# A decoder block on 8 cores: attention by a running product along the keys, other work dealt between its chunks of scores

**Profile.** The page is one execution under the profiler, slowest core; times in us unless marked ns, Lnnn a source line. Parts: engine busy times, 40 slices in busy tenths (PEclk is TensorE's granted clock), DMA queues, the critical chain, the costliest instruction groups (busy, mean ns, idle before and its releaser), DMA issues.

```text
span 2262.4 us, 30457 instructions; the slowest of 8 cores (2239.2 to 2262.4 us)
## 1 busy us (share of the span) xinstructions
PE 1845.2 (82%) x9864; PEld 798.8 (35%) x9864; DVE 816.8 (36%) x1197; ACT 1239.3 (55%) x1832; POOL 161.2 (7%) x227
## 2 busy tenths in 40 slices
PE   2999983468787878787878765899958989989998
PEld 2444431233333333333333321344423434434443
DVE  4588884633232323232323221222332223232212
ACT  6423213569899989888888998122133415233211
POOL 1000000001010101010100000011001100000000
PEclk9999996679999999999999999899979999999999
DMA  7212106013030303030302000644357634244241
GB/s 180 20 10 20 10 1 61 1 15 43 1 43 1 43 1 43 1 43 1 43 1 29 1 1 26 59 38 38 57 158 194 179 130 149 94 150 149 92 145 42
DMA packets 119432, 130.62 MB, mean 58 GB/s; under 512 B 77408, under 2 KB 102112, under 8 KB 111600
## 3 DMA queue, kind: packets, MB, share of 16 engines
q0 software_dynamic: 111472, 101.20, 24.3%
q1 hardware_dynamic: 7808, 27.48, 3.8%
HBM read 158.55 MB, written 22.02 MB: 80 GB/s over the span
## 4 chain that ended last, share of the span: by engine, by line
PE 65%; ACT 15%; issue 8%; DVE 6%; DMA 5%; ACTq 0%; DVEq 0%; POOL 0%; SPq 0%; POOLq 0%
PE pp L1081 10%; PE pp L1138 7%; PE pp L1121 6%; PE pp L1125 6%; ACT at L659 5%; PE pp L980 5%; PE pp L961 5%; PE pp L1042 4%; ACT et L646 4%; PE pp L1047 3%; PE pp L1031 3%; PE pp L1060 3%; ACT spt L651 3%; PE pp L1035 2%; PE pp L1097 2%
## 5 line engine op out<-in xcount | busy, mean ns | idle before, releaser
L852 DVE TENSOR_TENSOR St<-St,spt 128x1024 bf16<-128x1024 bf16 (+2 forms) x320 | 180.6, 564 | 622.0 <-PE pp L1047 529.6
L651 ACT ACTIVATE spt<-et 128x1024 bf16<-128x1024 f32 (+4 forms) x352 | 307.4, 873 | 32.8 <-ACT et L646 0.8
L646 ACT ACTIVATE et<-pp 128x1024 f32<-128x1024 f32 (+4 forms) x352 | 293.8, 835 | 51.5 <-PE pp L1035 37.4
L659 ACT ACTIVATE at<-pp 128x1024 bf16<-128x1024 f32 (+4 forms) x352 | 289.8, 823 | 7.5 <-PE pp L1047 7.2
L1042 PE MATMUL pp<-spt,negtri 128*128 128x512 bf16 (+4 forms) x704 | 180.5, 337 | 132.1 <-ACT spt L651 131.8
L980 PE MATMUL pp<-uT,wq 128*128 128x512 bf16 (+1 forms) x576 | 143.8, 370 | 64.2 <-DVE qp L777 28.4
L702 ACT ACTIVATE sl<-pp 128x512 f32<-128x512 f32 x88 | 52.2, 598 | 238.4 <-PE pp L1121 231.4
L760 DVE SCALAR_TENSOR_TENSOR ydve<-ubf,dwT,ydve 128x512 f32<-128x512 bf16 x224 | 168.3, 751 | 23.3
L1121 PE MATMUL pp<-u2T,wsl 128*128 128x512 bf16 x704 | 167.9, 382 | 10.7 <-DVE hT L904 7.5
L1047 PE MATMUL pp<-St,negones 128*128 128x512 bf16 (+3 forms) x640 | 174.0, 354 | 0.0
L1125 PE MATMUL pp<-u2T,wsl 128*128 128x512 bf16 x704 | 167.6, 381 | 0.0
(11 more groups left out here) (115 smaller groups left out, 1989.6 us busy)
## 6 DMA issues: line engine op xcount, KB each, us to landing
wsl<-wffin_bf POOLq DMA_DIRECT2D x44, 1024.0 KB, 6.0
wsl<-wo_bf POOLq DMA_DIRECT2D x16, 1024.0 KB, 6.6
wffin_bf<-w_ffn_in POOLq DMA_DIRECT2D x22, 512.0 KB, 8.3
xt<-x SPq DMA_DIRECT2D x16, 512.0 KB, 5.0
h<-x SPq DMA_DIRECT2D x16, 512.0 KB, 7.0
out<-tmpA SPq DMA_DIRECT2D x16, 512.0 KB, 2.7
wq<-w_in POOLq DMA_DIRECT2D x24, 256.0 KB, 14.6
wfo<-w_ffn_out POOLq DMA_DIRECT2D x11, 512.0 KB, 8.6
```

The lines of the kernel that those rows point to most:

```text
L646: e.activation(out=et[n % 3][:np_, :, cs:512], in_=ppv(z)[:np_, :, cs:512], func=AF.Exp).then_inc(et_done, 1)
L651: e.activation(out=spt[n % 4][:np_, :, cs:512], in_=et[n % 3][:np_, :, cs:512], func=AF.Ln, bias=1.0).then_inc(sp_done, 1)
L659: e.activation(out=at[n % 4][:np_, :, cs:512], in_=ppv(z)[:np_, :, cs:512], func=AF.Exp).then_inc(at_done, 1)
```

**Timings so far.**

| what | value |
|---|---|
| time, median of 3 runs (lowest, highest) | 2264.58 us (2257.79, 2348.67) |
| profiled execution: its time | 2264.0 us |
| its span, slowest core (fastest core) | 2262.4 us (2239.2 us) |
| busy PE / DVE / ACT / POOL | 82% / 36% / 55% / 7% |
| loads of weights on PE (overlap) | 35% |
| mean granted TensorE clock | 0.953 |
| DMA: moved, mean rate | 130.62 MB, 58 GB/s |

**Computes.**

```python
u = rms_norm(h, pre_mix_g); p = u @ w_in            # p_glu (2048), q, k, v (1024 each), gates (2048)
a, gate = split(p_glu); c = a * sigmoid(gate)
y = depthwise_conv(c, dw_w, width=31, causal) + dw_b
y_conv = silu(layer_norm(y)) @ w_conv_out
# stick-breaking attention, for each head; mask: key s < query t
z  = q @ k.T / 8
sp = where(mask, softplus(z), 0)
r  = cumsum(sp, axis=keys, reverse=True)
a  = exp(where(mask, z - r, -inf))
y_attn = (a @ v) @ w_attn_out
mix = (sigmoid(gates_c + b) * y_conv + sigmoid(gates_a + b) * y_attn) @ w_o
h = h + rms_norm(mix, post_mix_g)
a, b = split(rms_norm(h, pre_ffn_g) @ w_ffn_in)
h = h + rms_norm((silu(a) * b) @ w_ffn_out, post_ffn_g)
```

**Modification.** The attention is turned round: queries lie on the partitions and keys run along the free axis. With omega = sigmoid(-z/8) and beta = sigmoid(z/8) the weight of a key is beta of that key times the product of omega over all newer keys. A unit is one pair of heads and 128 queries (128 units, 16 to 2064 keys in each). For each of its 352 chunks of up to 512 keys of two heads TensorE makes the scores and ScalarE takes two sigmoids, one of them into float32; VectorE then runs a reversed product scan over all keys of the unit, one head at a time, and multiplies by beta. The SP queue transposes the weights by DMA (SBUF to SBUF), and TensorE multiplies by v for two units at a time. Norm tiles, projections, the gated linear unit, the convolution (all 31 taps on TensorE, with 64x64 diagonals), layer norm, gates and the product with w_conv_out are pieces that a planner deals between the chunks; all of them share three PSUM banks. What no longer has room in SBUF (convolution output, gates, half of the mix, attention output) goes to HBM and comes back. The product with w_attn_out and the gated sum are left for the end, two of its four groups beside the last attention units and two beside the first norms of the feed-forward part. Reciprocal roots are an addition and a pow on GpSimd instead of Ln and Exp on ScalarE. The slabs of feed-forward weights have three buffers instead of two and are loaded by the SP queue.

The core of the diff:

```diff
+def make_units():
+    units = []
+    for p in range(NP):
+        for m in (range(8) if p == 0 else PAIR_ORDER):
+            units += [(p, 2 * m), (p, 2 * m + 1)]
+    return units
+def nkeys(u):
+    return NM + 128 * (UNITS[u][1] + 1)
+def make_plan():
+    ...
+    for u in range(NU):
+        ch = chunks(u)
+        ...
+        if u:
+            plan.append(("SC", u - 1, 0))
+        ...
+        for c in range(len(ch)):
+            n6 = len(pend6)
+            plan.append(("Z", u, c))
+            for _ in range(n6):
+                flush6()
+            ...
+            part = el[len(el) * c // len(ch):len(el) * (c + 1) // len(ch)]
+            for x in part:
+                emit(x)
+            if c == (len(ch) - 1) // 2 and u:
+                plan.append(("SC", u - 1, 1))
+                ...
+        if u:
+            plan += [("MU", u - 1, 0), ("MU", u - 1, 1)]
+        ...
+        if u >= 4 and u % 2 == 0:
+            ...
+            plan.append(("AV", u // 2 - 2))
+            yv.append(u // 2 - 2)
 # TensorE
-                    for hh in range(2):     # s3: subtract the sum over newer keys
-                        ins = e.matmul(ppv(z)[:np_, hh, cs:512], negtri[:np_, :np_], spt[n % 4][:np_, hh, cs:512], start=False, ...)
-                    ...
-                            ins = e.matmul(ppv(z)[:np_, hh, cs:512], negones[:, :np_], St[par][:, hh, cs:512], start=False, ...)
+                    if n >= 2:
+                        e.wait_ge(be_done, n - 1)
+                    for h in range(2):
+                        ins = e.matmul(ppv(n % 2)[:, h, 0:w], qp[p % 2][64 * h:64 * h + 64, 128 * i:128 * i + 128],
+                                       kp[p % 2][64 * h:64 * h + 64, off:off + w], start=True, stop=True)
+                elif kind == "AV":
+                    ...
+                        for h in range(2):
+                            ins = e.matmul(bank(4)[64 * h:64 * h + 64, c0:256], vp[p % 2][:, kb, 64 * h:64 * h + 64],
+                                           aT[k % 2][:, kb, h, c0:256], ...)
+                    elif jk == "cv":
+                        for j in range(4 * piece, min(4 * piece + 4, CW)):
+                            for half in range(2):
+                                for tb in range(2):
+                                    t0 = 1024 * hf + 512 * tb + j
+                                    ins = e.matmul(bank(6 + half)[64 * tb:64 * tb + 64, :], Dg[c % 2][64 * half:64 * half + 64, j, :],
+                                                   ubf[c % 2][64 * half:64 * half + 64, t0:t0 + 512], ...)
 # ScalarE
-                    e.activation(out=et[...], in_=ppv(z)[...], func=AF.Exp)
-                    e.activation(out=spt[...], in_=et[...], func=AF.Ln, bias=1.0)
-                    e.activation(out=at[...], in_=ppv(z)[...], func=AF.Exp)
+                    e.activation(out=om[s][:, :, b + off:b + off + w], in_=ppv(n % 2)[:, :, 0:w], func=AF.Sigmoid, scale=-0.125)
+                    e.activation(out=be[s][:, :, b + off:b + off + w], in_=ppv(n % 2)[:, :, 0:w], func=AF.Sigmoid, scale=0.125)
 # VectorE
-                        e.tensor_tensor(out=St[par][...], in0=St[par][...], in1=spt[n % 4][...], op=ALU.add)
+                if kind == "SC":
+                    ...
+                    e.tensor_tensor_scan(out=aw[u % 3][:, h, E - 1:(b - 1 if b else None):-1], data0=om[u % 2][:, h, E:b:-1],
+                                         data1=ones1[:, 0:1].to_broadcast([128, n]), initial=1.0, op0=ALU.mult, op1=ALU.mult)
+                elif kind == "MU":
+                    ...
+                    e.tensor_tensor(out=aw[u % 3][:, h, b:E], in0=aw[u % 3][:, h, b:E], in1=be[u % 2][:, h, b:E], op=ALU.mult)
 # SP queue
+                elif it[0] == "MU":
+                    ...
+                    e.dma_start_transpose(out=aT[k % 2][:, 0:i + 2, h, cs:cs + 128],
+                                          in_=aw[u % 3][:, h, b:E + 112]).then_inc(tr[u % 3], 16)
 # GpSimd
+            def reciprocal_root(tile, src, eps, shape, signal, done):
+                e.tensor_scalar(out=tile, in0=src, scalar1=eps, scalar2=None, op0=ALU.add)
+                e.tensor_tensor(out=tile, in0=tile, in1=nhalf[:shape[0], 0:1].to_broadcast(shape), op=ALU.pow)
```

More of the change, by code:

```diff
@@ L55 @@
[L55 to L69, removed]
@@ L72, in conv_plan @@
[L72 to L86, removed]
-    plan = []
[L89 to L107, removed]
@@ new lines, in make_units, with chunks @@
+def make_units():
[4 more added lines that the diff above has]
+    return units
+UNITS = make_units()
+NU = len(UNITS)
+def nkeys(u):
+    return NM + 128 * (UNITS[u][1] + 1)
+def chunks(u):
+    n16 = nkeys(u) // 16
+    m = -(-n16 // 32)
+    out, a = [], 0
+    for c in range(m):
+        w = n16 // m + (1 if c < n16 % m else 0)
+        out.append((16 * a, 16 * w))
+        a += w
+    return out
@@ new lines, in job_pieces, with piece_cost, proj_jobs, pieces_of @@
+def job_pieces(job):
+    k = job[0]
+    if k == "nt" or (k in ("pk", "gg", "gla") and job[2] == 0) or (k == "pv" and job[2] == 4):
+        return 1
+    return {"cv": 8, "ls": 4}.get(k, 2)
+def piece_cost(job, k):
+    return {"nt": 0.6, "pv": 1.1, "cv": 0.95, "ls": 0.5}.get(job[0], 0.88)
+def proj_jobs(p):
+    return [("pq", p, g) for g in range(4)] + [("pk", p, cg) for cg in range(5)] + [("pv", p, vg) for vg in range(5)]
+def pieces_of(job):
+    return [("P", job, k) for k in range(job_pieces(job))]
@@ new lines, in elem_cost, with conv_script, glu, gates @@
+def elem_cost(el):
+    if el[0] == "P":
+        return piece_cost(el[1], el[2])
+    return {"LC": 0.5, "LQ": 0.5, "LS": 0.15, "GAP": 2.0}.get(el[0], 0.0)
+def conv_script():
+    s = [("WL", 0), ("WL", 1), ("DG", 0), ("DG", 1)]
+    def glu(c):
+        out = []
+        for cg in range(5):
+            out += pieces_of(("gg", c, cg)) + pieces_of(("gla", c, cg))
+        if c + 2 < KC:
+            out.append(("WL", c + 2))
+        return out
+    ga = [("ga", f, g) for f in range(KC) for g in range(4)]
+    def gates(n):
+        out = []
+        for _ in range(min(n, len(ga))):
+            job = ga.pop(0)
+            out += pieces_of(job)
+            if job[2] == 3 and job[1] + 2 < KC:
+                out.append(("GL", job[1] + 2))
+        return out
+    s += glu(0)
+    for c in range(KC):
+        if c == 2:
+            s += [("GL", 0), ("GL", 1)]
+        nxt = glu(c + 1) if c + 1 < KC else []
+        half = sum(job_pieces((k, 0, cg)) for cg in range(3) for k in ("gg", "gla"))
+        s += nxt[:half]
+        s += pieces_of(("cv", c, 0))
+        if c >= 3:
+            s += gates(3)
+        s += nxt[half:]
+        s += pieces_of(("cv", c, 1))
+        if c + 2 < KC:
+            s.append(("DG", c + 2))
+        if c >= 3:
+            s += gates(3 if c < KC - 1 else 32)
+    return s
@@ new lines, in ln_script, with stage1, silu @@
+def ln_script():
+    def stage1(G):
+        return ([("LC", G, 0), ("LC", G, 1)], [("P", ("ls", G), 0), ("P", ("ls", G), 1)], [("LQ", G, 0), ("LQ", G, 1)],
+                [("P", ("ls", G), 2), ("P", ("ls", G), 3), ("LT", G)])
+    def silu(G):
+        return [("LS", G, c) for c in range(KC)]
+    s = [("LL", 0), ("LL", 1)] + [("RL", n) for n in range(3)] + [("GAP",), ("GAP",)]
+    for G in (0, 1):
+        for st in stage1(G):
+            s += st + [("GAP",)]
+    n_ring = 3
+    for g in range(4):
+        s += silu(2 * g) + silu(2 * g + 1)
+        if g < 3:
+            s += [("LL", 2 * g + 2), ("LL", 2 * g + 3)]
+        for b in range(4):
+            st = stage1(2 * g + 2 + b // 2) if g < 3 else ([], [], [], [])
+            jobs = [("gc", g, 2 * b), ("gc", g, 2 * b + 1), ("co", g, 2 * b), ("co", g, 2 * b + 1)]
+            if b % 2:
+                s += st[1] + st[2]
+            for i, job in enumerate(jobs):
+                if i == 2:
+                    s += st[3] if b % 2 else st[0]
+                s += pieces_of(job)
+                if n_ring < 64:
+                    s.append(("RL", n_ring))
+                    n_ring += 1
+    return s
@@ new lines, in make_plan, with flush6, flush5, flush_for @@
+def make_plan():
+    plan = []
+    pend6, pend5 = [], []
+    def flush6():
+        job = pend6.pop(0)
+        plan.append(("E6", job))
+        if job[0] == "cv":
+            plan.append(("YS", job))
+        elif job[0] == "ga":
+            plan.append(("GS", job))
+        elif job[0] == "pv" and job[2] == 4 and 0 < job[1] + 1 < NP:
+            plan.append(("WQ", job[1] + 1))
+    def flush5():
+        job = pend5.pop(0)
+        mate = {"gla": "gg", "co": "gc"}.get(job[0])
+        while mate and (mate,) + job[1:] in pend6:
+            flush6()
+        plan.append(("E5", job))
+        if job[0] == "ls":
+            plan.append(("LP", job[1]))
+        if job[0] == "co":
+            plan.append(("TS", job))
+    def flush_for(kinds, p):
+        while any(j[0] in kinds and j[1] == p for j in pend6):
```

(345 more changed lines are left out.)

1286 lines of the change are left out of this document (601 added, 685 removed).

**After the run.** The kernel now needs 9.8% more time.

| | before | after |
|---|---|---|
| median of the runs | 2263.11 us | 2484.59 us |
| ratio, 95% interval | | 1.098 (1.094 to 1.102) |
| span of the profiled execution, slowest core | 2262.4 us | 2483.3 us |
| busy PE / DVE / ACT / POOL | 82 / 36 / 55 / 7% | 64 / 45 / 38 / 26% |
| mean granted TensorE clock | 0.953 | 0.818 |

What follows compares the result with a forecast made beforehand. The prediction took ScalarE (850 us), VectorE (about 930) and TensorE (about 900) to bound the loop together at 1,100 us. With 40 to fill, 20 to drain, 50 of mixing and 590 of feed-forward: 1,800 us, range 1,690 to 1,990.

Steps and rivals of the forecast that it cites:

- the sum: Whole kernel: 40 us fill, 1,100 loop, 20 drain, 50 rest of mixing, 590 feed-forward, together 1,800 us.
- the failed step: Reciprocal roots: counted only as leaving ScalarE, in the 590 us feed-forward part; no time given for GpSimd.
- relief of ScalarE: Feed-forward part: 590 us expected, against 612 before, with its roots leaving ScalarE.
- strongest way to the other side: Loop: DMA transposes deliver only about 50 GB/s and bound it at 1,600 us, total 2,320; chance of slower 0.04.
- Three engines near 900 us in the loop: Merged loop: busy time of ScalarE 850 us, VectorE about 930 us, TensorE about 900 us.
- 1,100 us for the loop: Merged loop: three engines near 900 us, bound together by two score tiles and short queues, take about 1,100 us.
- the second failed step: Merged loop: the estimate of about 1,100 us for three engines each near 900 us.
- the rival for this: Loop: DMA transposes hold it; cutting each to one block would save 200 us or more; no chance of its own.
- The ends: Outside the loop: 40 us to fill before it; 20 to drain, 50 of mixing and 590 of feed-forward after it.
- The 282,624 scores per partition: VectorE in the loop: scores stated per partition and head, the basis for pricing beta's product at 190 us and the scan.
- The other way: Loop: transposes at about 50 GB/s bound it at 1,600 us, total 2,320 us; chance of slower 0.04.
- the sign: Whole kernel: the change makes it faster, chance 0.94; within 2% 0.02, slower 0.04.

Runs made afterwards that it cites:

- attention alone: Changed kernel with layer norm root on ScalarE, further stripped of gated linear unit, convolution, layer norm, gates and w_conv_out product; final sum reads x instead: 1765.31 us.

**Why the prediction was wrong.**

The prediction said 1,800 us; the kernel took 2,485, against 2,263 before. The main cause is one instruction. The reciprocal root of the layer norm moved from ScalarE (Ln, Exp) to a pow on GpSimd over 128x256 float32. It takes 41.4 us; the eight of them come to 331 us, and VectorE sits idle for 331.5 us ahead of the product that needs it. With only this root put back on ScalarE the kernel took 2,155 us (0.952 of before), and with a multiplication in the place of the pow, on the same engine with the same waits, 2,154 us. The change without it is 5% faster than before; the pow costs 329 us (2,484.6 less 2,155.3) and turns that into 10% slower.

Point by point:

- **What was left out of the sum: the failed step.** GpSimd's pow stood in the sum at nothing, and it took 331 us. The prediction counted the move of the roots as a relief of ScalarE and gave GpSimd no term at all; its sum had three engines. Nor was the pow its strongest way to the other side, which was the transposes. No row of the kernel before had a pow, so its rate was as unknown as the transposes' was, and should have stood beside them as a risk. That the result has 256 columns was in the code of the change, against one for the roots of the other norms: over one column the same pow takes 0.56 us.
- **Why 331 us of GpSimd became 331 us of time.** Each engine works in program order. VectorE's product for the layer norm stood directly behind the statistics, and the attention's own work stood behind it. In the part of the loop with the layer norm (838 us) ScalarE then waited 183 us for beta to be read, and TensorE 133 us for a score tile and 289 us for the PSUM bank that VectorE's product with the gates had to read first. GpSimd is busy for 26% of the span, and it was the bound of the loop for nearly all of each pow.
- **Three engines near 900 us in the loop: right within a tenth.** Up to the last transpose TensorE was busy for 984 us, VectorE for 905, ScalarE for 817; expected were 900, 930 and 850. The two sigmoids took 299 us each (expected 294), the scans 618 (expected near 600), the product with beta 174 (190), the convolution in quarter arrays 135 (below 200). The Trainium skill, "DVE: opcode table, instruction layouts, handler registers and perf-mode slots", section 6 (Datapath and trigger behaviour), has the built-in scan at half throughput. The trace comes near to that: 4.44 us for the longest scans, of 2,064 elements (the shortest have 144), is 2.15 ns each, against 1.20 ns for a float32 addition, 1.8 times.
- **1,100 us for the loop: the second failed step.** Without the pow the loop takes 1,423 us (50 to 1,473 us). The prediction set it a fifth above the busiest engine, at 1,100 us. Attention and projections alone already take 1,041 us, at 780 of their busiest engine, and the other pieces add 382 us. The transposes were the rival for this: cut to one block each in the whole kernel, with the weights of the other keys left out, they give back 29 us. Coupling through two score tiles and program order is what the waits point to, but it is argued and not shown. A granted clock of 0.87 and 0.77 in the two parts of the loop and of 0.68 in the loop of attention alone, against 0.98 in the attention of before, makes TensorE's pieces longer, and with attention alone TensorE and VectorE also wait 124 us for transposed weights. How the 1,041 and the 382 us divide between order, buffers, PSUM banks, transposes and clock was not tried.
- **The ends: right.** 50 us to fill and 677 from the last transpose to the end, against 40 and 660.
- **Two slips in the working, without weight.** The 282,624 scores per partition are those of all 16 heads together (a head has 17,664), and they were priced as that. The other way, with transposes that hold the loop at 1,600 us, adds up to 2,300 us by the prediction's own terms, not to 2,320.

With the pow gone the time is still 165 us above the top of the range (1,990), so both steps were needed to put it right; the sign hung on the pow alone.

**What to carry to other kernels.**

When work moves to an engine that was idle, price it by the elements of its widest use; an operation that no row shows is a risk of its own, whatever its engine's load. Then ask what stands behind the instruction that waits for it: in program order a slow helper stops all that is dealt behind it, however unrelated. And work that is dealt into a loop which already waits on a ring of buffers fills gaps only in part: here pieces with 437 to 526 us of TensorE's work cost 382.

**What the runs showed of the hardware.**

- pow as a tensor operation on GpSimd: 0.56 us over 128x1, 41.4 us over 128x256, on the mean 0.16 us for each further column; a multiplication over the same 128x256 took 0.86 us. The addition ahead of it with an immediate took 1.7 us.

```profile
L855 POOL TENSOR_TENSOR st<-st,nhalf x48: 557/567/579, 1876.1 to 2476.7; 128x1 f32<-128x1 f32 x48
L855 POOL TENSOR_TENSOR rstd<-rstd,nhalf x17: 557/567/1433, 10.9 to 97.2; 128x1 f32<-128x1 f32 x16, 16x1 f32<-16x1 f32 x1
L855 POOL TENSOR_TENSOR rstd_t<-rstd_t,nhalf x8: 41152/41486/41493, 999.4 to 1637.5; 128x256 f32<-128x256 f32 x8
```

These are the instructions of that line of the changed kernel: count, shortest, median and longest in ns, first and last start.

- 64x64 matmuls with 512 columns in four quarters of the array: 1,984 in 134.7 us of busy time, 68 ns each, against 222 ns for the full-array ones of the convolution before (736 in 163.7 us), 3.3 to one, at a granted clock of 0.88 against 1.00. With diagonal matrices two quarters do what one of the full ones did, so the same work takes 136 ns in the place of 222. The Trainium skill, "TensorE: Matmul & The Clock Gate", section "Measured speedup vs the span model", has 3.07 for four row tiles of 32 rows (K=32, N=512); this trace, with quarters of 64 by 64, agrees in kind.

```profile
L1358 PE MATMUL pp<-ubf,Dg 64*64 64x512 bf16 x1984 | 134.7, 416 | 32.4 <-ACT sgl L1012 8.6 <-ACT sgl L1014 8.5 <-ACT kp L996 7.1
```

- DMA transposes from SBUF to SBUF: 71 MB less of them took the queue's packet time from 38.8% of 2,151 us to 17.7% of 2,124, that is 459 us of all 16 engines. By the two runs' difference that is an estimated 155 GB/s beside other traffic.
